# First head pair projected tile by tile, weights in one piece per partition, and the bias table's maximum moved later

## The edit

The first pair of "p" is projected tile by tile: keys and values of a tile when it has been transposed, queries and gates of the tile four before it. Its four weight tiles are held at once; the two added buffers lie over the memory of `wkv`. The host lays each weight tile out with 16 KB per partition in one piece, and the shared key/value weights likewise. The bias table's load and its maximum move into the steps, and its memory and that of the squared gains are others; the gains come in one transfer. TensorE no longer waits for the preamble. Two further weight tiles are loaded after the last normalization step of "p".

```diff
     loaded = []
 
+    hold = [True]
+
     def issue():
         if len(loaded) < len(groups):
-            i = len(loaded) % 2
+            i = len(loaded) % (4 if len(loaded) < 4 else 2)
             P.add("wl", {"g": groups[len(loaded)], "slot": i}, **{f"dw{i}": 16})
             loaded.append((i, P.get(f"dw{i}")))
 
     used = [0]
 
     def next_w(g):
-        while len(loaded) < used[0] + 2 and len(loaded) < len(groups):
+        while not hold[0] and len(loaded) < used[0] + 2 and len(loaded) < len(groups):
             issue()
         assert groups[used[0]] == g
         used[0] += 1
         return loaded[used[0] - 1]
 
-    issue()
+    for _ in range(4):
+        issue()
     xT = {}
...
-    def bproj(seq, hp):
+    def bproj(seq, hp, by_tile=None):
         P.add("ones_b", {"hp": hp, "pv_at": P.get("pv")})
         own, n = seq["own"], seq["slots"]
         items = []
@@ -180,6 +184,17 @@
                 items.append({"dst": name, "slot": slot, "grp": grp, "first": i == 0, "hp": hp, "j": i if name[0] in "QZ" else slot,
                               "what": {"K": "qk", "Q": "qk", "V": "v", "Z": "z"}[name[0]], "g": {"K": 3, "Q": 2}.get(name[0], 0) if name[0] in "KQ" else None,
                               "sc_free": free["sc"][hp % 2], "pv_free": free["pv"][hp % 2], "xtr_free": free["xtr"][hp % 2]})
+        if by_tile is not None:
+            of = {(it["dst"], it["slot"]): it for it in items}
+            items = []
+            for n in range(len(order_p) + LAG):
+                tile = [of[name, order_p[n]] for name in ("KBT", "VBE") if n < len(order_p)]
+                tile += [of[name, order_p[n - LAG]] for name in ("QTB", "ZGB") if n >= LAG and (name, order_p[n - LAG]) in of]
+                items += tile
+                by_tile.append(len(tile))
+            for it in items:
+                it["first"] = not it["grp"].get("seen")
+                it["grp"]["seen"] = True
         yield from pipe(items, [(3, qtr), (0, pj), (1, ev), (1, kst), (2, qtok), (3, qcp)])
...
         if seq["tag"] == "p":
-            gen = bproj(seq, 0)
-            first = norms(seq)
-            for i, _ in enumerate(first):
-                if i >= 4:
+            counts = []
+            gen = bproj(seq, 0, counts)
+            for i, _ in enumerate(norms(seq)):
+                if i == 3:
+                    P.add("rpb", {}, dcr=16)
+                for _ in range(2 if i == 3 else counts[i - 3] if i > 3 else 0):
                     next(gen)
+            P.add("shift", {}, sh=4)
+            issue()
+            issue()
+            hold[0] = False
...
-    w_in = dram("w_in", [D, DIN])
-    w_out = dram("w_out", [D, D])
+    w_grp = dram("w_grp", [G_OUT + 8, 128, 16 * 256])
+    w_kv = dram("w_kv", [128, 16 * 512])
     normw_t = dram("normw_t", [128, 16])
-    gains = dram("gains", [4, 128])
+    gains = dram("gains", [1, 512])
     rpbf = dram("rpbf", [1, 3720])
...
         wkv = place("wkv", [128, 16, 512], BF16, o_og)
+        ws += [place(f"ws{i}", [128, 16, 256], BF16, o_og + 8192 * (i - 2)) for i in (2, 3)]
         o_x = area(24576)
...
-        rpbt = place("rpbt", [128, 3720], F32, o_r)
-        gsqt = place("gsqt", [128, 512], F32, o_r + 14880)
+        rpbt = place("rpbt", [128, 3720], F32, o_r + 43520)
         o_g = area(13312)
+        gsqt = place("gsqt", [128, 512], F32, o_g)
...
-            for gi in range(4):
-                SP.dma_start(out=gt[:, gi, :], in_=gains[gi:gi + 1, :].partition_broadcast(128)).then_inc(sem["dc"], 16)
-            SP.dma_start(out=rpbt[:], in_=rpbf[0:1, :].partition_broadcast(128)).then_inc(sem["dc"], 16)
+            SP.dma_start(out=gt[:].rearrange("p g d -> p (g d)"), in_=gains[0:1, :].partition_broadcast(128)).then_inc(sem["dc"], 16)
             for s in P.steps:
...
+                elif kind == "rpb":
+                    SP.dma_start(out=rpbt[:], in_=rpbf[0:1, :].partition_broadcast(128)).then_inc(sem["dcr"], 16)
...
                     po.wait_ge("proj", at("proj"))
-                    POOL.dma_start(out=ws[s["slot"]][:], in_=w_src(s["g"])).then_inc(sem[f"dw{s['slot']}"], 16)
+                    POOL.dma_start(out=ws[s["slot"]][:].rearrange("p c n -> p (c n)"), in_=w_grp[s["g"], :, :]).then_inc(sem[f"dw{s['slot']}"], 16)
                 elif kind == "wkv":
                     po.wait_ge("xtr", at("xtr"))
-                    POOL.dma_start(out=wkv[:], in_=w_in[:, C_KV:C_KV + 512].rearrange("(c p) n -> p c n", p=128)).then_inc(sem["dwk"], 16)
+                    po.wait_ge("proj", at("proj"))
+                    POOL.dma_start(out=wkv[:].rearrange("p c n -> p (c n)"), in_=w_kv[:, :]).then_inc(sem["dwk"], 16)
                 elif kind == "bias":
...
+                    po.wait_ge("sh", 4 if hp == 1 else 0)
...
-            ac.wait_ge("ini", N_INI)
...
+                    ac.wait_ge("sh", 4)
...
-            dv.wait_ge("dc", 96)
+            dv.wait_ge("dc", 32)
...
-            DVE.tensor_reduce(out=gmx[:, 4:5], in_=rpbt[:], axis=AX.X, op=ALU.max).then_inc(ini, 1)
-            dv.wait_ge("ini", 8)
-            DVE.tensor_scalar(out=gmx[:, 5:6], in0=gmx[:, 4:5], scalar1=0.0, scalar2=None, op0=ALU.max).then_inc(ini, 1)
-            dv.wait_ge("iniA", 2)
-            dv.wait_ge("ini", 9)
-            DVE.tensor_tensor(out=negc[:, 1:2], in0=negc[:, 1:2], in1=gmx[:, 5:6], op=ALU.add).then_inc(ini, 1)
-            dv.wait_ge("ini", 10)
-            DVE.tensor_scalar(out=negc[:], in0=negc[:], scalar1=-1.0, scalar2=None, op0=ALU.mult).then_inc(ini, 1)
...
+                elif kind == "shift":
+                    sh = sem["sh"]
+                    dv.wait_ge("dcr", 16)
+                    DVE.tensor_reduce(out=gmx[:, 4:5], in_=rpbt[:], axis=AX.X, op=ALU.max).then_inc(sh, 1)
+                    dv.wait_ge("sh", 1)
+                    DVE.tensor_scalar(out=gmx[:, 5:6], in0=gmx[:, 4:5], scalar1=0.0, scalar2=None, op0=ALU.max).then_inc(sh, 1)
+                    dv.wait_ge("iniA", 2)
+                    dv.wait_ge("sh", 2)
+                    DVE.tensor_tensor(out=negc[:, 1:2], in0=negc[:, 1:2], in1=gmx[:, 5:6], op=ALU.add).then_inc(sh, 1)
+                    dv.wait_ge("sh", 3)
+                    DVE.tensor_scalar(out=negc[:], in0=negc[:], scalar1=-1.0, scalar2=None, op0=ALU.mult).then_inc(sh, 1)
...
-            pe.wait_ge("ini", N_INI)
...
-    w_in2 = np.ascontiguousarray(np.asarray(w_in, f32)[0])
-    w_out2 = np.ascontiguousarray(np.asarray(w_out, f32)[0])
+    w_cols = np.concatenate([np.asarray(w_in, f32)[0], np.asarray(w_out, f32)[0]], axis=1).reshape(16, 128, -1)
+    w_grp = np.ascontiguousarray(w_cols.reshape(16, 128, G_OUT + 8, 256).transpose(2, 1, 0, 3)).reshape(G_OUT + 8, 128, 16 * 256)
+    w_kv = np.ascontiguousarray(w_cols[:, :, C_KV:C_KV + 512].transpose(1, 0, 2)).reshape(128, 16 * 512)
```

More of the change, by code:

```diff
@@ L13 @@
 D = 2048
-DIN = 6656
 HD = 128
@@ L19 @@
 META = 12
+LAG = 4
 G_QA, G_ZA, G_QB, G_KB, G_VB, G_ZB, G_OUT = 0, 6, 10, 14, 18, 22, 26
@@ L169, in make_plan @@
     marks = {"out": 0, "aproj": 0}
+    order_p = list(range(12)) + [META]
     free = {"sc": [0, 0], "pv": [0, 0], "xtr": [0, 0], "pr": [(0, 0), (0, 0)]}
-    def bproj(seq, hp):
+    def bproj(seq, hp, by_tile=None):
         P.add("ones_b", {"hp": hp, "pv_at": P.get("pv")})
@@ L435, in build_program @@
         psB = es.enter_context(nc.psum_tensor("psB", [128, 2, 512], F32))
-        names = ["dc", "dcp", "ini", "iniA", "dwk", "xst", "xb", "xtr", "pr0", "pr1", "pr2", "proj", "ev0", "ev1", "vev", "qst", "qp", "qr",
+        names = ["dcr", "sh", "dc", "dcp", "ini", "iniA", "dwk", "xst", "xb", "xtr", "pr0", "pr1", "pr2", "proj", "ev0", "ev1", "vev", "qst", "qp", "qr",
                  "qt", "ttr", "tcp", "sc", "bex", "pv", "rl", "og", "asc", "oev"]
-        names += [f"{n}{i}" for n in ("dxf", "dw", "dbias") for i in range(2)] + [f"{n}{i}" for n in ("drope", "dxr", "dout") for i in range(4)]
+        names += [f"{n}{i}" for n in ("dxf", "dbias") for i in range(2)] + [f"{n}{i}" for n in ("drope", "dxr", "dout", "dw") for i in range(4)]
         sem = {n: es.enter_context(nc.semaphore(n)) for n in names}
@@ L482, in qk_dst @@
             return (KBT if s["dst"] == "KBT" else QTB)[s["hp"] % 2][:, :, j * 128:(j + 1) * 128]
[L484 to L487, removed]
         def sync_program():
@@ L881, in build_program @@
     return nc
-N_INI = 11
+N_INI = 7
 def _rope_tables(rows, cols):
@@ L974 @@
             "bias_p": _tables("p", 128, tiles, copied, rpb2), "bias_s": _tables("s", 32, order, set(), rpb2),
-            "w_in": w_in2, "w_out": w_out2, "normw_t": normw_t, "gains": gains, "rpbf": rpb2.reshape(1, -1), "identd": np.eye(128, dtype=f32),
+            "w_grp": w_grp, "w_kv": w_kv, "normw_t": normw_t, "gains": gains.reshape(1, 512), "rpbf": rpb2.reshape(1, -1), "identd": np.eye(128, dtype=f32),
         })
```

## What the kernel has to compute

```python
def encoder_layer(h, norm_w, w_in, ..., rpb, w_out, rope_tabs):
    u = rms_norm(h, norm_w) @ w_in                      # 2048 -> 6656 columns
    qa, ka, va, za, qb, kb, vb, zb = jnp.split(u, split_points(), axis=-1)
    qa = apply_axial_rope(rms_norm(qa, q_norm_a), rope_tabs)   # 8 heads of 128
    ka = apply_axial_rope(rms_norm(ka, k_norm_a), rope_tabs)   # 2 key/value heads
    ya = global_gqa(qa, ka, va) * jax.nn.silu(za)
    qb = rms_norm(qb, q_norm_b)                                # 8 heads of 128
    kb = rms_norm(kb, k_norm_b)
    yb = neighbourhood_attention(qb, kb, vb, rpb) * jax.nn.silu(zb)  # 8 x 16 window + 16 meta tokens
    y = jnp.concatenate([ya, yb], axis=-1) @ w_out
    return h + y
```

## Baseline

| What | Value |
|---|---|
| time, median of 3 | 2691.62 us (2688.99 to 2769.77) |
| profiled execution | 2696.19 us, span of its slowest core 2695.1 us |
| TensorE busy over the span | 86% |
| ScalarE, VectorE, GpSimd busy | 56%, 41%, 20% |
| transfers of GpSimd's queue over the span | 137520 packets, 83.92 MB, 23.8% of 16 engines |
| 0 to 30 us | TensorE busy 0.00 us, DMA share 0.96 |
| 30 to 95 us | TensorE busy 42.17 us, granted clock 0.89, DMA share 0.59 |
| 95 to 150 us | TensorE busy 53.19 us, clock 1.00, DMA share 0.70 |
| first bias addition of the windowed attention | starts at 154.7 us |
| first output projection | first projection at 1568.4 us; DMA share 0.89, 0.86, 0.80 and 0.83 in the four 60 us from 1560 to 1800 us |
| second output projection, 2560 to 2696 us | TensorE busy 120.53 us, DMA share 0.83 |
| the same 136 us, GpSimd's queue, six weight tiles | 12384 packets, 6.29 MB, 38.2% of 16 engines |

### One profiled run, no edit

The page is one execution under the profiler, slowest core; times in us unless marked ns, Lnnn a source line. Parts: engine busy times, 40 slices in busy tenths (PEclk is TensorE's granted clock), DMA queues, the critical chain, the costliest instruction groups (busy, mean ns, idle before and its releaser), DMA issues.

```text
span 2695.1 us, 59173 instructions; the slowest of 8 cores (2667.6 to 2695.1 us)
## 1 busy us (share of the span) xinstructions
PE 2309.5 (86%) x20948; PEld 1678.6 (62%) x20948; DVE 1113.6 (41%) x2225; ACT 1511.3 (56%) x3271; POOL 549.0 (20%) x973
## 2 busy tenths in 40 slices
PE   3897979589999789999999957799797778799988
PEld 2786867444444576555555535688686645585577
DVE  5643545489998630000000013334454357702222
ACT  3444454477776337999999911124444445339900
POOL 0000000068888740000000000000000038710000
PEclk9998989699999999999999978999898889999999
DMA  8673343166664551000000078865443214560079
GB/s 197 132 109 58 52 62 48 35 226 231 233 234 172 91 83 17 1 1 2 1 2 1 2 150 194 175 105 71 58 56 50 32 52 108 93 81 2 2 155 190
DMA packets 209953, 240.13 MB, mean 89 GB/s; under 512 B 9472, under 2 KB 196608, under 8 KB 196608
## 3 DMA queue, kind: packets, MB, share of 16 engines
q0 software_dynamic: 137520, 83.92, 23.8%
q1 hardware_dynamic: 53712, 135.63, 15.5%
q10 hardware_dynamic: 18432, 16.79, 1.8%
HBM read 303.44 MB, written 16.78 MB: 119 GB/s over the span
## 4 chain that ended last, share of the span: by engine, by line
PE 58%; DMA 13%; DVE 9%; issue 7%; ACT 7%; POOL 5%; DVEq 0%; ACTq 0%; SPq 0%; POOLq 0%
PE psA L822 15%; PE psB L822 14%; PE psB L872 13%; PE psA L859 10%; DMA xf<-xall 3%; DMA ws<-w_out 3%; POOL wt L558 3%; PE psA L798 2%; DVE xb L667 2%; DMA y<-ysb 2%; ACT xb L582 2%; ACT PTB L618 2%; DMA xres<-xloc_p 1%; POOL wxg L549 1%; PE psA L848 1%
## 5 line engine op out<-in xcount | busy, mean ns | idle before, releaser
L626 ACT ACTIVATE PT<-psA,negc 128x1024 bf16<-128x1024 f32 x640 | 649.9, 1186 | 7.5 <-PE psA L859 5.1
L872 PEld LDWEIGHTS psB<-VAE,PT 128*128 128x128 bf16 (+1 forms) x5248 | 316.8, 97 | 274.4 <-issue 251.6
L822 PE MATMUL psB<-ws,xnT 128*128 128x256 bf16 x3584 | 445.7, 279 | 24.8 <-ACT ZGB L612 20.2
L822 PE MATMUL psA<-ws,xnT 128*128 128x256 bf16 x3584 | 446.2, 280 | 20.1 <-ACT ZGB L612 19.7
L872 PE MATMUL psB<-VAE,PT 128*128 128x129 bf16 (+1 forms) x5248 | 407.6, 219 | 19.8 <-DVE OE L766 12.6
L822 PEld LDWEIGHTS psB<-ws,xnT 128*128 128x128 bf16 x3584 | 350.3, 100 | 77.6 <-issue 30.3
L822 PEld LDWEIGHTS psA<-ws,xnT 128*128 128x128 bf16 x3584 | 351.3, 100 | 72.7 <-issue 24.6
L859 PE MATMUL psA<-QTA,KAT 128*128 128x512 bf16 (+1 forms) x1312 | 394.5, 381 | 0.6 <-ACT OGA L612 0.6
L599 ACT ACTIVATE junk<-wk 128x128 bf16<-128x128 f32 x612 | 184.1, 301 | 259.9 <-DVE wk L695 251.9
L766 DVE COPY OE<-psB 128x516 f32<-128x516 f32 x32 | 22.3, 696 | 706.9 <-PE psB L872 706.9
L582 ACT ACTIVATE xb<-xf 128x2048 bf16<-128x2048 f32 x93 | 177.6, 1910 | 212.1 <-PE psA L798 64.8
(11 more groups left out here) (86 smaller groups left out, 2535.4 us busy)
## 6 DMA issues: line engine op xcount, KB each, us to landing
xf<-xall SPq DMA_DIRECT2D x64, 1024.0 KB, 5.6
ws<-w_in POOLq DMA_DIRECT2D x48, 1024.0 KB, 9.7
ws<-w_out POOLq DMA_DIRECT2D x16, 1024.0 KB, 15.4
y<-ysb ACTq DMA_DIRECT2D x128, 128.0 KB, 5.9
xf<-xloc_p SPq DMA_DIRECT2D x13, 1024.0 KB, 5.1
xf<-xloc_s SPq DMA_DIRECT2D x10, 1024.0 KB, 10.5
rope<-rope_p SPq DMA_DIRECT2D x65, 128.0 KB, 5.5
xres<-xloc_p SPq DMA_DIRECT2D x64, 128.0 KB, 7.0
```

Of the source, the lines that this page charges most:

```text
L626: ACTE.activation(out=PT[p][:].rearrange("p (a n) -> p a n", a=2), in_=psA[:, 2 * pr:2 * pr + 2, :], func=ACT.Exp, bias=negc[:, 0:1]).then ...
L822: ins = PE.matmul(proj_bank(pu)[:, 0:n], lhsT=lhs, rhs=w[:, c, :], start=(c == 0), stop=(c == 15))
L872: ins = PE.matmul(pso(j), lhsT=pt[:m, i * 512 + j * 128:i * 512 + (j + 1) * 128], rhs=VAE[:m, c, g, 0:129], start=(s["u"] == 0 and i == 0 ...
```

## Expected

Where weights are repacked, transfers were taken to bound the kernel only in the two output projections. First output projection -32, second -8, start +15 us: -25 us, giving 2666 us, range 2638 to 2694.

## Measured

New time over old: 1.0197, so slower.

| | before | after |
|---|---|---|
| time, median | 2690.3 us (4 runs, 2687.85 to 2769.77) | 2745.35 us (4 runs, 2738.13 to 2829.72) |
| after / before | | 1.0197, 95% interval 1.0154 to 1.024 |

The kernel became about 2% slower; 2666 us had been forecast. The highest run of each column was disturbed (one die at a lower clock) and is left out of the ratio.

The account below looks back on a forecast made before the run.

Parts of the forecast that it names:

- The start loses 15 us: Before the first attention: first bias addition near 170 us instead of 154.7, although the first normalization begins near 12 instead of 26.
- five early tiles: First pair's projections at the start: five early token tiles take 37 us.
- The eight late tiles: First pair's projections: each late tile's key projection waits for the 2.3 us eviction; 11.8 us per tile, 94 for eight.
- the first pair's last projection, forecast near 150 us: End of the start: the first pair's projections end near 150 us, where they ended before.
- The two weight tiles and the bias table: Queued behind the 40th of the first pair's 42 projections: 5.7 + 5.7 + 10.6 us of transfers before the first bias addition.
- The first output projection gains 32 us: Stage about 208 us long, over 80% full of transfers; about ten tiles' worth of cheaper weights pass there: -32 us.
- The price of a weight tile: Weight transfers: a repacked tile costs 5.7 us of all sixteen engines instead of 8.7, estimated from the bias table.
- the 42.5 us of the weight tile: First output projection: TensorE waits 42.5 us for the second weight tile behind the shared key/value weights.
- The second output projection gains 8 us: Second output projection: TensorE idles about 15 us there, and repacked weights gain 8 us.
- the strongest way to a slower kernel: Output projections: large weight packets hold up 1 KB rows, nothing gained, late bias remains, 2707 us; slower by over 2%: 0.02.
- the alternating functions: First pair's tiles: ScalarE's function tables for gates alternate with the norms'; nothing was counted for it.

## Afterwards

### Why the prediction was wrong

**The main cause.** The kernel is slower because the first pair is projected tile by tile, with its four weight tiles loaded at once and the bias table issued behind its projections. With that put back to group by group, and the weight layout and the late bias maximum kept, the time was 1.0016 of the kernel before (0.9992 to 1.0041) instead of 1.0197, and the first bias addition came at 153.7 us instead of 197.6. The layout alone gave 1.0018: what it gains in the first output projection it loses in the second.

Of the 44 us by which the first bias addition comes later, about 22 are the first pair's last projection (176.2 us instead of 154.2 on the slowest core of each), and issuing the bias table ahead of the two weight tiles gives back 19.

The forecast was -32 us in the first output projection, -8 in the second and +15 at the start; measured, at the median of the cores, were -13, +19 and +44.

**"The start loses 15 us": the sign was right, the size was 44.** Added up on one core (core 7), from the first transposes to the landing of the bias table: five early tiles 56.3 us where 37 had been forecast, from there to the end of the 40th projection 96.9 where 94 had been, and from there to the landing of the table 28.6 where 22 had been.
- The step that failed is the five early tiles, from the first transposes at 16.8 us to the sixth tile's at 73.1. The forecast gave no working for its 37 us. Token loads fill 43 of the first 56 us of the chain of waits, and four weight tiles and the bias vector share the transfers with them: with the order put back, and so two weight tiles at the start, ScalarE's squares of the sixth tile began at 48.1 us instead of 59.6 (medians over the cores).
- The eight late tiles were sized nearly right, with the wait for the eviction in them, but the first pair's last projection, forecast near 150 us, came at 176.2 (154.2 before); the two behind the 40th took 6.2 us, since TensorE waited there for norms.
- In sum, up to the 40th projection, TensorE began 13.6 us earlier but was idle for 46.3 us after its first instruction, against 24.3 before, and 10.9 us longer busy at a clock of 0.91 instead of 0.95.
- The two weight tiles and the bias table, issued behind the 40th projection, were put at 22 us of transfers; the table alone took 27.1 us from its issue. Issuing it first moved the bias addition from 197.6 to 178.6, and then the next weight tile held TensorE up: it landed 10.6 us after its issue.

A late tile takes 12.6 us with 9.4 us of work for TensorE, and by what was tried no single wait makes the difference. TensorE hands its transposes to VectorE, which works in order: 2.3 us eviction, 1.3 us scaling of the next tile, 0.6 us of a norm. Projections laid one tile behind removed the eviction wait of 33.1 us, while the wait for the norm grew from 12.8 to 43.3 us; first bias addition 177.9 instead of 178.6. More distance to the norm gave 5.0 us, gates taken out of the tiles 4.6. With the bias table first and gates last, 20 us of the loss before the first attention remain (174.0 against 153.7), which only the whole order gave back; how they divide among eviction, VectorE's order, the clock and the slower supply of tokens stays open.

**"The first output projection gains 32 us": it gained 13, and 8 to 10 with the layout alone.** The price of a weight tile was right (5.8 us of all engines against 8.7, 5.7 forecast). The step that failed is to take the engines' time as the bound of that stage. The forecast also read the 42.5 us of the weight tile on the chain of waits as TensorE's wait; they run from its issue to its landing, and TensorE waited 28.0 us of them (25 at the median of the cores). That wait went entirely, but those for output rows grew from 28.5 to 39.5 us, which leaves the 13 or so. The chain there still ran through residual and output rows of 6 to 17 us each. Weight packets a quarter as long left the span at 175 us, with 37.5 us of waits for output rows, so the rows there wait for something else too; what, stays open.

**"The second output projection gains 8 us": it lost 19.** The step that failed is that the rows would gain from freer engines. TensorE had hardly waited for rows there (5.2 us in six waits), so there was little to gain; after the change it waited 21.3 us for them and was busy 10.7 us longer. What holds the rows up is what the prediction named as the strongest way to a slower kernel, large weight packets ahead of 1 KB rows; but there it was priced at no gain, not at a loss, and a slower kernel got a chance of 0.02. An 8 KB packet occupies its engine for 0.73 us (0.217 x 161 us x 16 engines over 768 packets), and a tile of 128 rows has eight rows on each engine. While a weight tile passed, 102 packets of the output rows' queue went beside 100 of its own, so each row met about one of them: 8 x 0.73 = 5.8 us, near the 5 to 7 us for which VectorE stood still each of the six times. With 2 KB packets, 0.21 us each, the stage took 137.0 us instead of 151.1, although the engines were busier. In the Trainium skill, "DMA: Bandwidth & Descriptors", section "Queues, rings and completion order", it says that each engine takes its queues in turn and changes only at the end of a packet, of typically some 9 to 17 descriptors. That the queues take turns agrees with these counts; that long packets hold the others up agrees with these two runs; of bundles of 9 or more the counts show nothing, since they fit one 8 KB packet to one row. The wait has a second price: after five of these six waits, of 2.6 to 4.5 us, TensorE ran the next 16 products in 2.9 to 3.6 us instead of 1.75, where 3.57 is the time at the lower of its two clock levels, and in four of the five the 16 behind them in 2.2 to 2.9 us; after the sixth, of 3.1 us, it took 1.9.

**Table loads.** The prediction counted nothing for the alternating functions. The trace shows two loads of 1.28 us in each late tile, and the chain of waits goes through one of them. With the gates out of the tiles, and the loads with them, tiles came every 10.1 us instead of 12.4, where a gate's projection is 1.8; so the loads and all else that a gate brought cost about 0.5 us a tile by this estimate, 4 us for eight tiles. The same skill, "ScalarE: Activation LUTs", section "What ACT_TABLE_LOAD costs", gives 1283 ns for the load, as here.

### What to carry to other kernels

Laying work into the gaps of a stage that moves in steps can cost more than the gaps hold, if each step then has waits of its own, as here 2.5 us for an eviction and more for a norm: ask which engine's in-order burst each step must pass, and count it once per step, wherever the new work is laid. When loads move ahead or are held, look at what stands behind them in the issuing engine's order; here a bias table slipped behind 40 projections. Larger packets made the transfer cheaper here and its neighbours slower: before packing a bulk load, look for small rows on the critical path that share the engines, and try a middle size.

### What the runs showed of the hardware

- Time of one packet on its engine as written in this kernel's weight loads, with conversion from f32 to bf16: 512 bytes 0.07 us, 2 KB 0.21 us, 8 KB 0.73 us (queue share x 16 engines x window, over the packets); a tile of 1 MB costs 8.7, 6.6 and 5.8 us of all sixteen engines.
- Beside two weight tiles in 8 KB packets instead of 512-byte ones, the same 1860 KB load of the bias vector took 27.0 us instead of 15.3, and the two tiles 18.4 instead of 31.2 (medians of the two).
- While a weight tile passed in 8 KB packets, the engines took one packet of it to about one 1 KB row of the queue of output rows (100 to 102 packets in 5 us).
- Issuing a weight tile cost GpSimd 1.16 us on average in 1 KB pieces of the source and 0.56 us in one piece per partition; two of the shorter ones, 0.4 us each, stand on the chain of waits ahead of the first bias table.
